# Two pairs of convolution products from the unnormed input, with the normed inputs and the first chunk's taps dealt out anew

**Trace summary.** One profiled execution on the slowest core, in us unless ns is written; L12 is line 12 of the kernel. 1 busy time (PEld: TensorE's weight loads), 2 busy tenths in 40 slices (PEclk: granted clock), 3 DMA queues, 4 the chain that ended last, 5 costly groups with the idle time before them and its releaser, 6 DMA issues. The chain is left out here.

```text
span 603.1 us, 12585 instructions; the slowest of 8 cores (601.9 to 603.1 us)
## 1 busy us (share of the span) xinstructions
PE 589.4 (98%) x4778; PEld 551.2 (91%) x4778; DVE 383.2 (64%) x967; ACT 267.3 (44%) x686; POOL 202.3 (34%) x227
## 2 busy tenths in 40 slices
PE   7999999999999999999999999999999999999898
PEld 6599899899999989989989989998889999998897
DVE  3758694596397387478469469472655054999634
ACT  5743344325316305414424425328653065698641
POOL 3328326316315335325424433300000011598110
PEclk9999999999999999999999999999999999999999
DMA  8855007106204304403501600625567948776681
GB/s 251 284 175 184 36 0 244 38 0 204 78 1 154 127 1 141 140 1 107 175 1 73 208 2 11 235 74 172 169 204 221 317 174 262 237 220 207 177 279 37
DMA packets 25020, 84.75 MB, mean 141 GB/s; under 512 B 3072, under 2 KB 4864, under 8 KB 24960
## 3 DMA queue, kind: packets, MB, share of 16 engines
q1 hardware_dynamic: 24960, 83.94, 43.1%
HBM read 83.41 MB, written 0.52 MB: 139 GB/s over the span
## 5 line engine op out<-in xcount | busy, mean ns | idle before, releaser
L148 PE MATMUL all_bank_p<-layer_h_hi,all_w_hi 128*128 128x336 f32 (+2 forms) x488 | 167.4, 343 | 1.0 <-DVE layer_h_lo L1134 1.0
L150 PE MATMUL all_bank_p<-layer_h_hi,all_w_lo 128*128 128x336 f32 (+2 forms) x488 | 161.3, 331 | 0.0
L149 PE MATMUL all_bank_p<-layer_h_lo,all_w_hi 128*128 128x336 f32 (+2 forms) x488 | 161.3, 330 | 0.0
L196 POOL TENSOR_TENSOR all_w_lo<-all_w_raw,all_w_hi 128x1024 fp32r<-128x1024 f32 x38 | 90.5, 2383 | 130.7 <-ACT all_w_hi L190 130.7
L148 PEld LDWEIGHTS all_bank_p<-layer_h_hi,all_w_hi 128*128 128x128 f32 x488 | 91.7, 188 | 10.0 <-issue 4.0
L150 PEld LDWEIGHTS all_bank_p<-layer_h_hi,all_w_lo 128*128 128x128 f32 x488 | 91.7, 188 | 5.8
L149 PEld LDWEIGHTS all_bank_p<-layer_h_lo,all_w_hi 128*128 128x128 f32 x488 | 91.8, 188 | 4.8
L837 ACT ACTIVATE at_x_or_values_and_prob<-at_x_or_values_and_prob,at_bias 128x520 f32<-128x520 f32 x32 | 23.4, 732 | 132.7 <-DVE at_bias L1090 132.7
L1025 DVE TENSOR_TENSOR at_rope_parts_or_mixed<-all_bank_p,all_sin 64x160 f32<-64x160 f32 (+3 forms) x120 | 70.2, 585 | 1.6
L1022 DVE TENSOR_TENSOR at_rope_parts_or_mixed<-all_bank_p,all_cos 128x512 f32<-128x512 f32 (+2 forms) x38 | 27.9, 734 | 44.3 <-PE all_bank_p L150 38.7
L527 PE MATMUL all_bank_p<-all_h_queries,all_w_raw 128*128 128x160 f32 x352 | 50.5, 300 | 0.0
(11 more groups left out here) (294 smaller groups left out, 1096.0 us busy)
## 6 DMA issues: line engine op xcount, KB each, us to landing
all_w_raw<-w SPq DMA_DIRECT2D x136, 512.0 KB, 5.6
all_w_raw<-xt SPq DMA_DIRECT2D x8, 512.0 KB, 3.7
at_x_or_values_and_prob<-xk SPq DMA_DIRECT2D x5, 512.0 KB, 9.4
all_h_queries<-xq SPq DMA_DIRECT2D x1, 640.0 KB, 12.2
all_cos<-xk SPq DMA_DIRECT2D x1, 512.0 KB, 13.4
all_sin<-xk SPq DMA_DIRECT2D x1, 512.0 KB, 14.0
at_deep_prob<-xk SPq DMA_DIRECT2D x1, 512.0 KB, 15.2
all_cos<-pw SPq DMA_DIRECT2D x1, 512.0 KB, 6.3
```

The source lines that it names most:

```text
L148: pe.matmul(out, lhs[0], rhs[0], start=first, stop=False)
L149: pe.matmul(out, lhs[0], rhs[1], start=False, stop=False)
L150: return pe.matmul(out, lhs[1], rhs[0], start=False, stop=last)
L196: eng.tensor_tensor(self.lo[n % NW][:], self.raw[SPLIT[n] % NRAW][:], f(self.hi[n % NW][:]), ALU.subtract).then_inc(self.s_lo, 1)
```

**Timings so far.**

| what | number |
|---|---|
| median of 3 runs | 605.78 us (605.02 to 606.04) |
| profiled execution, its own time | 604.95 us |
| its span on the slowest core | 603.1 us |
| busy over the span: TensorE, VectorE, ScalarE, GpSimd | 589.4, 383.2, 267.3, 202.3 us |
| granted TensorE clock of the slowest core | 1.00 |
| 520 to 530 us: TensorE, VectorE, ScalarE, GpSimd busy | 10.00, 8.70, 9.45, 9.84 us |
| 530 to 540 us: the same | 9.62, 9.93, 8.59, 9.38 us |
| 540 to 550 us: the same | 9.49, 9.93, 8.40, 9.52 us |
| `gated_input` starts, chunks 1 to 7 | 520.41, 527.18, 532.64, 538.09, 543.54, 549.00, 554.45 us |
| pair products start on TensorE, chunks 1 to 4 | 513.04, 517.46, 521.81, 526.38 us |

**Reference program.**

```python
def _rmsnorm(x, g):
    y = x * lax.rsqrt(jnp.mean(x * x, axis=-1, keepdims=True) + RMS_EPS)
    return y * g

def _conv_branch(h, w_in, dw_w, dw_b, ln_g, ln_b, w_out):       # h = _rmsnorm(x, pre_norm_g)
    a, b, z = jnp.split(h @ w_in, 3, axis=-1)                   # 1024 channels each
    u = a * jax.nn.sigmoid(b)
    u = causal_depthwise_conv(u, dw_w) + dw_b                   # 31 taps per channel
    u = jax.nn.silu(_layernorm(u, ln_g, ln_b))
    return (u * jax.nn.silu(z)) @ w_out
...
x = x + _rmsnorm(y, post_norm_g[i])
x = x + (p[i] @ ple_w_proj[i]) * jax.nn.sigmoid(x @ ple_w_gate[i])
```

**Patch.** Chunk 1's pair of products is now taken from `xg` as well, and scaled by `rstd` afterwards (`scaled_product`); TensorE waits for all eight normed inputs ahead of chunk 2's pair. VectorE makes the normed inputs 0 and 1 ahead of the first `gated_input`, the other six among its taps of chunk 0, and the two scaled products of chunk 1 near the end of those taps. ScalarE and GpSimd take 18 taps of chunk 0 instead of 13, 13 of them ahead of the sigmoid of chunk 1 and 5 behind it; VectorE takes 13 instead of 18.

```diff
@@ -1232,8 +1232,9 @@
 
 
 
-NA = [13] * (KC - 1) + [10]
+NA = [18] + [13] * (KC - 2) + [10]
 ND = [TAPS - n for n in NA]
+FIRST_TAPS = 13
 NRING = 4
 
 DVE_NORM = 6
@@ -1484,8 +1485,10 @@
 
                         multiply_two(blks, two, NQ, xg, lambda k: (s_xg, k + 1), 4)
                     elif c == 1:
-                        multiply_two(blks, two, NQ, y, lambda k: (s_h, k + 1))
+                        multiply_two(blks, two, NQ, xg, lambda k: (s_xg, k + 1))
                     else:
+                        if c == 2:
+                            pe.wait_ge(s_h, KC)
                         for blk, job in zip(blks, two):
                             multiply(blk, job, NQ, y)
                     if c >= 3:
@@ -1576,12 +1579,12 @@
                     act.activation(squares[:, c, :], x2[:, c, :], ACT.Square).then_inc(s_psq, 1)
                     act.activation(xg[:, c, :], x2[:, c, :], ACT.Copy, scale=chan[:, PRE1, c:c + 1]).then_inc(s_xg, 1)
 
-                def taps(c):
+                def taps(c, part):
 
                     q = c % 2
                     act.wait_ge(s_u, c + 1)
                     wait(act, s_cv, c - 1)
-                    for n in range(NA[c]):
+                    for n in part:
                         g = tap_index.get((c, n), 0)
                         if n >= 2 and g >= len(tap):
                             act.wait_ge(s_padd, tap_added(g - len(tap)))
@@ -1617,18 +1620,22 @@
                 load_table(ACT.Sigmoid)
                 for c in range(KC + 1):
                     if c < KC:
-                        if c == 0:
-                            act.wait_ge(s_scaled, 1)
+                        if c < 2:
+                            act.wait_ge(s_scaled, 2 * c + 1)
                         else:
                             act.wait_ge(*product("b", 1, c))
                         wait(act, s_u, c - 1)
-                        act.activation(sig[c % 2][:], sig[0][:] if c == 0 else bank("b", 1, c)[:, 0:NQ], ACT.Sigmoid).then_inc(s_csig, 1)
+                        act.activation(sig[c % 2][:], sig[c][:] if c < 2 else bank("b", 1, c)[:, 0:NQ], ACT.Sigmoid).then_inc(s_csig, 1)
                     if c == KC:
                         load_table(ACT.Silu)
                         for i in range(2):
                             z_silu(i)
-                    if c >= 1:
-                        taps(c - 1)
+                    if c == 0:
+                        taps(0, range(FIRST_TAPS))
+                    elif c == 1:
+                        taps(0, range(FIRST_TAPS, NA[0]))
+                    else:
+                        taps(c - 1, range(NA[c - 1]))
                 for c in range(2, 6):
                     z_silu(c)
                 act.wait_ge(s_ppmm[1], PP1_EARLY + 1)
@@ -1747,13 +1754,13 @@
                 def scaled_input(c):
                     dve.scalar_tensor_tensor(y[:, c, :], x2[:, c, :], chan[:, PRE1, c:c + 1], rstd[:], ALU.mult, ALU.mult).then_inc(s_h, 1)
 
-                scaled_input(0)
-                dve.wait_ge(*product("b", 1, 0))
-                dve.tensor_tensor(sig[0][:], bank("b", 1, 0)[:, 0:NQ], rstd[:], ALU.mult).then_inc(s_scaled, 1)
-                scaled_input(1)
-                dve.wait_ge(*product("a", 1, 0))
-                dve.tensor_tensor(u[0][:], bank("a", 1, 0)[:, 0:NQ], rstd[:], ALU.mult).then_inc(s_scaled, 1)
-                for c in range(2, KC):
+                def scaled_product(kind, c, to):
+                    dve.wait_ge(*product(kind, 1, c))
+                    dve.tensor_tensor(to[:], bank(kind, 1, c)[:, 0:NQ], rstd[:], ALU.mult).then_inc(s_scaled, 1)
+
+                scaled_product("b", 0, sig[0])
+                scaled_product("a", 0, u[0])
+                for c in range(2):
                     scaled_input(c)
 
                 def gated_input(c):
@@ -1763,9 +1770,9 @@
                     dve.wait_ge(s_csig, c + 1)
                     if c >= 2:
                         dve.wait_ge(s_atap, first_tap[c - 1])
-                    if c == 0:
-                        dve.wait_ge(s_scaled, 2)
-                    dve.tensor_tensor(u[q][:], u[0][:] if c == 0 else bank("a", 1, c)[:, 0:NQ], sig[q][:], ALU.mult).then_inc(s_u, 1)
+                    if c < 2:
+                        dve.wait_ge(s_scaled, 2 * c + 2)
+                    dve.tensor_tensor(u[q][:], u[c][:] if c < 2 else bank("a", 1, c)[:, 0:NQ], sig[q][:], ALU.mult).then_inc(s_u, 1)
 
                 def convolved(c):
 
@@ -1794,6 +1801,10 @@
                         else:
                             dve.wait_ge(s_dtap, dve_taps(c - 1) + n - 1)
                             dve.scalar_tensor_tensor(dst, src, wk, dst, ALU.mult, ALU.add).then_inc(s_dtap, 1)
+                        if c == 0 and n % 2 == 1 and n // 2 + 2 < KC:
+                            scaled_input(n // 2 + 2)
+                        if c == 0 and ND[0] - 3 <= n < ND[0] - 1:
+                            scaled_product(*(("b", 1, sig[1]), ("a", 1, u[1]))[n - ND[0] + 3])
                         if n == ND[c] // 3 and c >= 1:
                             convolved(c - 1)
                         if n == ND[c] // 3 + 1 and c >= 1:
```

**Effect.** The edit cost 2.2% of the run time.

The changed kernel took 619.38 us (median of 6 runs, 618.27 to 620.78), against 605.02 to 606.04 us of the kernel before: slower, with a ratio of 1.0215 (95% interval 1.0198 to 1.0231). In three further runs beside the changed kernel the kernel before took 607.82, 614.78 and 660.12 us; the ratio leaves disturbed runs out.

A forecast was written before the change was run, and what follows sets the result against it. VectorE was taken to set the pace over the convolution chunks, with TensorE then limiting the gain: 3.1 us of slack less 2.1 left about 1.0 us, booked as 605.8 - 0.9 = 604.9 us, range 603.6 to 608.2.

The forecast's parts named there:

- the sum: At the last mean, 3.1 us of TensorE slack less 2.1 leaves about 1.0 us gain; end at 605.8 - 0.9 = 604.9 us.
- the treatment of the pause: Ahead of chunk 2's pair, TensorE idles about 2.9 us for the eighth normed input; later pauses absorb the delay.
- the strongest way to slower: After the 2.9 us pause the clock falls, chunk 2's pair takes twice 4.4 us, end near 609 us; slower: chance 0.24.
- VectorE's early start: Ahead of chunk 0's taps on VectorE, the first gate starts near 513.7 us instead of 515.35.
- VectorE's wait for GpSimd: At the join of chunk 0, the 1.23 us wait should go; VectorE's chain gains 1.0 to 1.5 us.
- TensorE's slack: After chunk 2's pair, starting 2.1 us later, pauses of 1.8 us for means and 1.3 us for a bank absorb this.

**Why the prediction was wrong.**

The forecast was 604.9 us, slightly faster or level, from a sum of small shifts on VectorE and TensorE. The measured 619.4 us is the price of a lower TensorE clock, which the sum left out.

- **The main cause.** The change makes TensorE wait 3.23 us for the last normed input. In the traced execution the granted clock then fell to 0.50 on all eight cores for 3 to 7 us, returned to 1.00, and 11 to 13 us after the restart fell to 0.81 on six of them, until the end of the kernel. The cores without the second fall ended at 603 us and the slowest with it at 617.4 us: 14.2 us. On another chip, where the changed kernel took 619.5 us, a pause of 3.15 us put into the kernel before by one wait, with nothing else changed, gave 620.1 us and both falls (0.50 on five cores, 0.81 on six), against 614.9 us of the kernel before there; and the changed kernel with its normed inputs moved back ahead of the first gate (VectorE's `gated_input` of chunk 0), so that no such pause is left, took 605.5 us at a clock of 1.00. On a third chip the changed kernel with products put into its pause ran level with the kernel before (ratio 1.000, 0.999 to 1.002), in its trace at a clock of 1.00; without those products it was not run there.
- **The step that failed** is the treatment of the pause. The prediction saw it (2.9 us forecast, 3.23 measured) and booked it as harmless delay that TensorE's later pauses would absorb. It named a fall of the clock as the strongest way to slower, but with the wrong size: chunk 2's pair at half speed and an end near 609 us. The pair did take 6.0 to 7.6 us instead of 4.5 in the cores with the half clock, but that is the cheap part: core 0, with the half clock alone, reached its last mean 0.7 us later than the kernel before (51.73 against 51.05 us after the last products of chunk 0's pair started), and ended at 603.2 us. The second, longer fall was not thought of, and the range ended at 608.2 us.
- **VectorE's early start** was right: the first gate came 1.8 us earlier, measured from chunk 0's pair of products, against 1.65 by the forecast. Chunk 0 on VectorE then cost 6.6 us from gate to gate against 6.3 by the forecast's starts, since two taps and a normed input in turn, 0.81 us in the first rounds, took 0.91 in the later ones (why was not tested), and the second gate was only 0.25 us earlier, where 0.4 was forecast.
- **VectorE's wait for GpSimd** on chunk 0 went nearly as forecast (1.23 to 0.2 us), but part of the gain went into a wait behind it: with TensorE's pause filled, 1.1 us at the third gate was 0.6 us at the fourth, as VectorE waited 0.41 us for GpSimd on chunk 1. Forecast were 1.0 to 1.5 us to the end.
- **TensorE's slack** held: with the pause filled chunk 2's pair started 2.3 us later (forecast: 2.1), and still the last mean was 0.55 us earlier, against about 1.0 us in the sum. Without the clock the sum was right in sign and about twice too large, and the times show no gain (ratio 1.000).

What stays open: what brings 0.81. Whether it is the pause itself or the common restart of eight cores after it was not tested: cores fell to 0.81 whether or not they had been at 0.50, and shifting the pause on some of the cores was not tried. A pause of 3 us is not needed either. On one chip the changed kernel with its normed inputs first, and the one with products in its pause, showed 0.81 for some 15 us on cores that had been at 1.00. And on the chip of the 619.5 and 620.1 us the kernel before, whose pause ahead of chunk 1's pair is 0.83 us and ends near 513 us, had one or two pairs of cores at a mean clock of about 0.97 in 12 of 13 runs. No trace of such a run was kept, but its numbers allow an estimate. A mean of 0.973 over 612 us misses 16.5 us of the full clock, which is 87 us at 0.81; 0.970 over 614 us gives 97 us. If the low clock lasted to the end, it began between about 517 and 526 us, soon after the short pause. The changed kernel with its normed inputs first, which has neither pause, kept a mean clock of 0.997 or more there in all its four runs. That fits a short pause as the start of 0.81 on that chip, but it was not tested.

**What to carry to other kernels.**

When a change makes TensorE wait on all cores at once, do not price the pause by its length and the slack behind it alone: look at what the clock does after it, and count a fall that lasts to the end of the kernel among the cases. Here 3.2 us of waiting cost 14 us. On one chip an order of the inputs in which no such pause arises took that back, and on another the kernel with its pause filled ran level with the kernel before. Compare kernels on one chip only: the median of the kernel before ranged from 605.8 to 629.8 us over the chips used here. Read the clock of each core first: in the changed kernel two cores that ended at 603 us had already said that no chain of work was much longer.

**What the runs showed of the hardware that was not expected.**

- In the changed kernel, after TensorE had stood idle for 3.2 us, the granted clock was 0.50 for 3 to 7 us, differing from core to core in one execution (1.00 again at 522 us on core 1, at about 525 us on cores 3, 5 and 6). It does not come each time: in a second trace of the changed kernel core 5 stayed at 1.00 after the same pause. The Trainium skill, in "TensorE: Matmul & The Clock Gate", Part 1: The HAM clock gate, says that the clock is halved when the engine has been idle and is given back after activity; the trace agrees, with 0.50 on all eight cores of that execution.
- A third level, 0.81, came to cores 4 to 7 within half a microsecond of each other, near 530.6 us (each core by its own span), and stayed to the end, 87 us later. On another chip it came and went: cores 4 to 7 were at 0.81 from 521 to 536 us in the changed kernel with all normed inputs ahead of the first gate, with no such pause before it.
- The Trainium skill, in the same part of "TensorE: Matmul & The Clock Gate", names a peak-current limiter that takes a whole die to 13/16 of its clock once three of its cores run dense products, and holds it there while they last. The level agrees (13/16 is 0.81). Two things differ, and the measurement decides: cores 0 and 1 stayed at 1.00 while cores 2 and 3 of the same die were at 0.81, and the kernel before held 1.00 over its 603 us with TensorE 98% busy on eight cores.
